# Hybrid encoder step with product-key experts: three tile groups of three instead of four, and one expert value row of each pair on VectorE instead of one or two

## The chip, the cores and the metric

The kernel runs on one core of one Trainium2 chip. Its engines are TensorE (PE in the profile, its weight loads PEld), VectorE (DVE), ScalarE (ACT), GpSimd (POOL) and SyncE (SP); POOL issues the gathers of expert rows, SP all other transfers. The metric is device time in microseconds, lower is better. Everything is float32.

## The reference

One layer is computed for 1024 prompt tokens and 64 sample tokens. A combined projection feeds three branches (gated linear attention, forgetting attention over all earlier tokens, cross-attention into 256 memory tokens); they are gated, projected and added to x. Then each token retrieves experts, 8 heads of 16:

```python
q = (xb @ w_q).reshape(blk, PEER_HEADS, 2, PEER_DHALF)
s = einsum('thpc,hpkc->thpk', q, sub_keys)          # two sides of 128 scores a head
s1, i1 = top_k(s[:, :, 0], 16); s2, i2 = top_k(s[:, :, 1], 16)
top, pos = top_k((s1[..., :, None] + s2[..., None, :]).reshape(blk, 8, 256), 16)
idx = take_along_axis(cidx, pos, axis=-1)           # cidx = i1 * 128 + i2
g = softmax(top, axis=-1)
a = gelu(einsum('thkd,td->thk', take(u_tab, idx), xb))
out = einsum('thk,thkd->td', g * a, take(v_tab, idx))
```

## The kernel before

Tokens lie in nine tiles: 0 to 7 of 128 prompt tokens and tile 8 of 64 sample tokens. A front, computed for a group of tiles at once, so that each weight is read once for a group, consists of: `in_prep` (load x, norm, transpose), `in_unit` (24 units for three tiles: 8 column chunks of the input projection by tiles, each 8 matmuls of 451 columns, stored to DRAM), `mix` and `fox` (the mixers of one tile after another; `fox` is a head of forgetting attention over the tile's block and all blocks before it), `past` (the sample's cache), `gate` (24 units, 8 column blocks by 3 branches, each 8 + 4 matmuls as wide as the group's tokens), `out` (output projection, residual, second norm, transpose) and `sco` (all heads' key scores, 4 column blocks by tiles, stored to DRAM). A column block k of the scores holds the heads 2k and 2k + 1. The score weights themselves are the product of two inputs and are made once, in the `pre` steps beside the first front, with the keys and values of the prompt's memory.

The experts of a tile are worked off in pairs of rows: 64 pairs for a prompt tile (8 heads, 8 pairs each), 32 for tile 8, 544 in all. For one pair GpSimd gathers two slots of a ring of 8 (`ring`; a slot is a row of u and of v, 8 KB a token, 1 MB for 128 tokens), three pairs ahead. VectorE forms two dots over 1024 (`dot`, L1700). ScalarE applies gelu and the softmax weight (`weigh`, L1344 and L1347). The value row is then added in one of two ways: on TensorE, as two matmuls of 512 columns with a diagonal of the weights (`diag`, L1355; L1181) summed in PSUM `p_y`; or on VectorE ("apart"), as one scalar_tensor_tensor into `ysb` (L1716), after the next pair's dots. A slot is free for the next gather when its row has been added. VectorE also picks the next head's experts, spread over a head's pairs (`pick`).

The order is a list, `PLAN`, of (expert step, front steps beside it): the fronts of group g + 1 are spread over the pairs of group g in proportion to hand-set costs. All engines follow it, each in order; SP and TensorE take a row's front steps ahead of its pair, VectorE and ScalarE the pair first and the projection, gate and score steps after the next pair. Which rows go to VectorE stands in a table, `APART`: none for the last group's tiles; both for a pair beside which the list has an `in_unit`, `gate`, `out` or `sco` step (a long pair; not for the first pair of a tile); else one. In all 166 pairs have both rows there, 66 of them in the 192 pairs of tiles 3 to 5.

The lines that matter most:

```python
GROUPS = ([0], [1, 2], [3, 4, 5], [6, 7, 8])
...
            two = long and not (r == 0 and q == 0)
            rows.append(() if i >= GROUPS[-1][0] else (0, 1) if two else (1,))
...
    m_w = [rcube(8192 + n * 4096, DT, 512) for n in range(2)]
    skT = rcube(8192, 16, NK)
    wq = [rflat[:, 10240 + k * 1024:11264 + k * 1024] for k in range(3)]
    rw = [rcube(13312 + k * 1024, DT, NK) for k in range(2)]
```

The last lines are places in the ring that the `pre` steps use before the first gather.

Of the kernel before, what the change touches and what calls it, by code (L numbers as in the profile page):

```python
# [170 lines left out]


PLAN = make_plan()


def rows_apart():


    rows = []
    for expert, beside in PLAN:  # L180
        if expert and expert[0] == "pair":
            _, i, r, q = expert
            long = any(step[0] in ("in_unit", "gate", "out", "sco") for step in beside)
            two = long and not (r == 0 and q == 0)
            rows.append(() if i >= GROUPS[-1][0] else (0, 1) if two else (1,))
    return rows


APART = rows_apart()
APART_BEFORE = [sum(len(x) for x in APART[:n]) for n in range(len(APART) + 1)]  # L190
SUMMED_BEFORE = [sum(len(x) < PAIR for x in APART[:n]) for n in range(len(APART) + 1)]


def apart(n):

    return APART[n]


def apart_before(n):
    return APART_BEFORE[n]  # L200


def summed_before(n):

    return SUMMED_BEFORE[n]

# [82 lines left out]

# [1621 lines left out]
```

## Time and profile before

| | us |
|---|---|
| median of 2 runs | 4309.84 |
| fastest and slowest of them | 4307.49, 4312.18 |
| the profiled execution's own time | 4316.36 |
| its span in the trace | 4314.6 |

| engine | busy us | share of the span |
|---|---|---|
| TensorE | 3156.9 | 73% |
| VectorE | 3013.9 | 70% |
| ScalarE | 1514.2 | 35% |
| GpSimd | 1223.6 | 28% |

The transfers move 1471.5 MB, 341 GB/s over the span. No engine is busy throughout, so shares of the whole span say little; the page is read by stages, cut at the first dot of the tile with which each begins, and within a stage by the kind of front step that stands beside the pairs.

### The profile page before, as it was taken

How to read it: one execution, taken by the hardware profiler on the slowest of the kernel's cores; microseconds unless marked ns; L12 is line 12 of the kernel's file. 1: busy time of each engine (PE TensorE's matmuls, PEld its weight loads, DVE VectorE, ACT ScalarE, POOL GpSimd, SP SyncE). 2: the span in 40 equal slices, each digit the busy share in tenths (PEclk: the TensorE clock that was granted, in tenths of full speed). 3: DMA queues.
4: the chain of work that ended last, by engine and by line, in shares of the span. 5: the costliest groups of instructions: out<-in, count | busy, mean ns of one | idle time of the engine just before them, and what ended most of it. 6: DMA issues, size and time to landing. Idle time of an engine off the chain costs nothing. (4 is left out here: it accounts for less than half of the span.)

```text
span 4314.6 us, 32736 instructions
## 1 busy us (share of the span) xinstructions
PE 3156.9 (73%) x9555; PEld 1655.2 (38%) x9555; DVE 3013.9 (70%) x6215; ACT 1514.2 (35%) x3513; POOL 1223.6 (28%) x1122
## 2 busy tenths in 40 slices
PE   5785866985967769977676767658867667777767
PEld 2572345831434445532232444325532222222222
DVE  0213665767877769868897887768868977667687
ACT  1211154423136645422322654434432233333333
POOL 0001111223321222323343222242323444444433
PEclk9897967986977789988798777669978899999999
DMA  4767856989986788989999888788979999999998
GB/s 166 268 222 288 355 191 229 378 335 392 410 319 226 277 313 353 388 321 419 372 412 378 301 305 322 271 334 354 401 303 408 401 414 421 421 415 412 408 372 370
DMA packets 277896, 1471.50 MB, mean 341 GB/s; under 512 B 40581, under 2 KB 91781, under 8 KB 127125
## 3 DMA queue, kind: packets, MB, share of 16 engines
q0 software_dynamic: 156672, 1140.92, 66.5%
q1 hardware_dynamic: 121044, 328.49, 20.4%
q8 instruction: 76, 1.25, 0.1%
q14 instruction: 104, 0.84, 0.1%
HBM read 1408.90 MB, written 60.40 MB: 341 GB/s over the span
## 5 line engine op out<-in xcount | busy, mean ns | idle before, releaser
L1815 POOL DMA_INDIRECT c_ring<-in_uv,l_idx x1088 | 1216.7, 1118 | 3067.6 <-DVE l_ysb L1716 1858.0
L1181 PE MATMUL c_p_y<-c_ring,l_diag 128*128 128x512 f32 (+1 forms) x2152 | 1234.0, 717 | 546.1 <-ACT l_diag L1355 537.5
L1700 DVE CUSTOM_DVE_ANT_0 c_ring<-c_ring,l_h_cur 128x1024 f32<-128x1024 f32 x1088 | 1302.4, 1220 | 353.9 <-DMA c_ring<-in_uv,l_idx 346.0
L1181 PEld LDWEIGHTS c_p_y<-c_ring,l_diag 128*128 128x128 f32 (+1 forms) x2152 | 432.3, 216 | 1207.2 <-ACT l_diag L1355 757.9
L1344 ACT ACTIVATE l_gel<-l_dots 128x2 f32<-128x2 f32 x544 | 110.7, 203 | 1730.7 <-DVE l_dots L1700 1729.4
L1716 DVE SCALAR_TENSOR_TENSOR l_ysb<-c_ring,l_wgt,l_ysb 128x1024 f32<-128x1024 f32 x550 | 705.0, 1282 | 15.1
L1344 ACT ACT_TABLE_LOAD x207 | 265.6, 1283 | 61.2 <-DVE l_dots L1700 57.8
L1347 ACT ACTIVATE l_wgt<-l_gel,l_gw 128x1 f32<-128x1 f32 x1088 | 261.3, 287 | 18.0
L874 PE MATMUL c_PB<-c_area 128*128 128x451 f32 (+1 forms) x576 | 227.0, 549 | 0.9 <-DMA c_area<-in_w_in 0.9
L874 PE MATMUL c_PC<-c_area 128*128 128x451 f32 (+1 forms) x576 | 223.1, 542 | 1.7 <-DMA c_area<-in_w_in 1.7
L1086 PE MATMUL c_PA<-c_area 128*128 128x128 f32 (+3 forms) x512 | 133.2, 417 | 86.4 <-DMA c_area<-hT_sp 58.0
L1355 ACT ACTIVATE l_diag<-c_ident,l_wgt 128x128 f32<-128x128 f32 x474 | 176.4, 397 | 11.3
L874 PEld LDWEIGHTS c_PB<-c_area 128*128 128x128 f32 (+1 forms) x576 | 106.9, 187 | 120.6 <-issue 117.6
L874 PEld LDWEIGHTS c_PC<-c_area 128*128 128x128 f32 (+1 forms) x576 | 105.1, 184 | 118.2 <-issue 114.5
L1086 PEld LDWEIGHTS c_PA<-c_area 128*128 128x128 f32 x512 | 94.4, 205 | 125.5 <-issue 93.9
L1131 PE MATMUL c_PA<-c_area 128*128 128x512 f32 (+1 forms) x288 | 134.0, 625 | 7.0 <-ACT c_area L1310 6.9
L1026 PE MATMUL c_PC<-c_ident,c_area 128*128 128x128 f32 (+2 forms) x328 | 65.6, 315 | 89.1 <-ACT c_area L1288 45.7
L1131 PE MATMUL c_PB<-c_area 128*128 128x512 f32 (+1 forms) x288 | 127.0, 597 | 2.4 <-DMA c_area<-rw_sp 2.4
L1086 PE MATMUL c_PC<-c_area 128*128 128x128 f32 (+3 forms) x512 | 124.9, 398 | 0.0
L1086 PE MATMUL c_PB<-c_area 128*128 128x128 f32 (+3 forms) x512 | 124.6, 397 | 0.0
L1114 PE MATMUL c_PA<-c_area 128*128 128x512 f32 (+1 forms) x192 | 93.5, 645 | 33.1 <-DMA c_area<-in_w_out 23.2
L1086 PEld LDWEIGHTS c_PC<-c_area 128*128 128x128 f32 x512 | 89.6, 194 | 34.8 <-issue 5.3
(275 smaller groups left out, 3628.4 us busy)
## 6 DMA issues: line engine op xcount, KB each, us to landing
c_area<-in_w_gb SPq DMA_DIRECT2D x32, 2304.0 KB, 11.7
c_area<-in_w_in SPq DMA_DIRECT2D x32, 1804.0 KB, 11.4
c_area<-rw_sp SPq DMA_DIRECT2D x16, 2048.0 KB, 11.9
c_ring<-in_uv,l_idx POOLq DMA_INDIRECT x1088, 10.4
c_area<-in_w_out SPq DMA_DIRECT2D x8, 2048.0 KB, 16.2
proj<-c_area SPq DMA_DIRECT2D x64, 225.5 KB, 7.6
c_area<-proj SPq DMA_DIRECT2D x8, 1288.0 KB, 5.7
c_area<-in_x_all SPq DMA_DIRECT2D x16, 512.0 KB, 17.2
```

The source lines that it names most:

```text
L874: ins = mm_(banks[2 + u % 4][:T, :PW], hT_in[:, dt, j * 128:j * 128 + T], w[:, dt * PW:(dt + 1) * PW], start=dt == 0, stop=dt == DT - 1)
L1026: ins = tr_(PC[:widths[b], (b % 4) * 128:(b % 4) * 128 + T], prob[h % 2][:T, b * 128:b * 128 + widths[b]], c.ident[:T, :T])
L1086: mm_(ps[:, 0:N], w[:, at:at + 128], g_hT[:, e, 0:N], start=e == 0, stop=e == DT - 1)
L1114: ins = mm_((PA, PB)[j % 2][:T, half * 512:(half + 1) * 512], mixT[:, dt, j * 128:j * 128 + T], w[:, dt * 512:(dt + 1) * 512], start=dt == ...
L1131: ins = mm_(banks[v % 4][:T, :], hT_out[:, dt, j * 128:j * 128 + T], w[:, dt * 512:(dt + 1) * 512], start=dt == 0, stop=dt == DT - 1)
L1181: ins = mm_(p_y[:T, e * 512:(e + 1) * 512], diag[:, j, :T], ring[:, j, D + e * 512:D + (e + 1) * 512], start=r == 0 and q == 0 and k == 0, ...
L1344: a_(gel[:, c0:c0 + PAIR], dots[:, c0:c0 + PAIR], ACT.Gelu).then_inc(s_ae, 1)
L1347: ins = nc.scalar.mul(wgt[:, c0 + k:c0 + k + 1], gel[:, c0 + k:c0 + k + 1], gw[:, head % 3, c0 + k:c0 + k + 1])
L1355: ins = nc.scalar.mul(diag[:, (n * PAIR + k) % RING, :T], unit[:, :T], wgt[:, c0 + k:c0 + k + 1])
L1700: ins = nc.vector.tensor_tensor_reduce(out=ring[:, j, 0:D], in0=ring[:, j, 0:D], in1=h_cur[i % 2][:, :], scale=1.0, scalar=0.0, op0=ALU.mu ...
L1716: nc.vector.scalar_tensor_tensor(out=y[:T, :], in0=ring[:T, j, D:2 * D], scalar=wgt[:T, col:col + 1], in1=y[:T, :], op0=ALU.mult, op1=ALU. ...
L1815: nc.gpsimd.indirect_dma_start(out=ring[:, j, :], out_offset=None, in_=t_in["uv"][:, :], in_offset=bass.IndirectOffsetOnAxis(ap=idx[:, hea ...
```

## The change

There are three groups of three tiles. The first front now makes tiles 0 to 2 with no pair beside it, up to the first column block of their scores; its last nine steps (`sco` of blocks 1 to 3) move beside the first pairs. Then the 192 pairs of tiles 0 to 2 stand beside the front of 3 to 5, and the 192 of 3 to 5 beside the front of 6 to 8, in the same order of steps as before. Of each pair of the first two groups VectorE adds one row and TensorE the other; the last group stays on TensorE. A head's scores are loaded as soon as their own unit is stored. The loads for `pre` are issued two steps earlier, `pre` stands two steps later (beside the 24 units), and the score weights are stored in four pieces of 2 MB instead of sixteen of 512 KB.

```diff
-GROUPS = ([0], [1, 2], [3, 4, 5], [6, 7, 8])
+GROUPS = ([0, 1, 2], [3, 4, 5], [6, 7, 8])
...
+def apart(n):
+    return ALL_PAIRS[n][0] < GROUPS[-1][0]
+
+def apart_before(n):
+    return sum(apart(k) for k in range(n))
...
-    plan = [(None, [s]) for s, _ in front_steps(0)]
+    front = front_steps(0)
+    late = 3 * len(GROUPS[0])
+    first, rest = front[:-late], front[-late:]
+    plan = [(None, [s]) for s, _ in first]
     for e in range(PRE_STEPS):
-        at = e if e < 8 else e + 2
-        plan[at] = (("pre", e), plan[at][1])
+        plan[e + 2] = (("pre", e), plan[e + 2][1])
...
-        ahead = front_steps(g + 1) if g + 1 < len(GROUPS) else []
+        ahead = (rest if g == 0 else []) + (front_steps(g + 1) if g + 1 < len(GROUPS) else [])
...
-    wq = [rflat[:, 10240 + k * 1024:11264 + k * 1024] for k in range(3)]
-    rw = [rcube(13312 + k * 1024, DT, NK) for k in range(2)]
+    wq = [rflat[:, at:at + 1024] for at in (14336, 15360, 5120)]
+    rw = [rcube(at, DT, 4 * NK) for at in (1024, 10240)]
+
+    def rw_place(r):
+        return rw[r // 4 % 2][:, :, r % 4 * NK:(r % 4 + 1) * NK]
...
+        def pre_loads():
+            sp.dma_start(m_x[:, :, :], t_in["mem"].rearrange("(a p) d -> p a d", p=128)).then_inc(s_pre, 16)
...
                 open_run(("in", g, 0))
+                if g == 0:
+                    pre_loads()
...
         def load_sc(n):
...
-            if r == 0 and i == first_of(g):
-                scores_stored(g)
+            v = sco_unit(g, r // 2, i - first_of(g))
+            sp.wait_ge(s_cput[v % 3], 16 * (v // 3 + 1))
...
-                sp.wait_ge(s_pe, e - 1)
-                dst = rw_sp[(r - 1) // 4].rearrange("p (a b) -> p a b", a=DT)
-                sp.dma_start(dst[:, :, ((r - 1) % 4) * 128:((r - 1) % 4 + 1) * 128], rw[(r - 1) % 2][:, :, :])\
-                    .then_inc(s_rw[(r - 1) % 2], 16)
+                if r % 4 == 0:
+                    sp.wait_ge(s_pe, e - 1)
+                    n = r // 4 - 1
+                    sp.dma_start(rw_sp[n], rw[n % 2][:, :, :].rearrange("p a b -> p (a b)")).then_inc(s_rw[n % 2], 16)
...
-            rows_here = [k for k in range(PAIR) if k not in apart(n)]
-            if not rows_here:
-                return
             pe.wait_ge(s_diag, n + 1)
-            for k in rows_here:
+            for k in range(1 if apart(n) else PAIR):
...
         def values(n):
-            if n < 0:
+            if n < 0 or not apart(n):
                 return
...
-            T, y = width_of(i), ysb[i % 2]
-            for m_, k in enumerate(apart(n)):
-                j, col, done = (n * PAIR + k) % RING, q * PAIR + k, apart_before(n) + m_
+            T, j, col = width_of(i), (n * PAIR + 1) % RING, q * PAIR + 1
...
             if n >= RING // PAIR:
-                if summed_before(n - RING // PAIR + 1):
-                    pool.wait_ge(s_vdone, summed_before(n - RING // PAIR + 1))
+                pool.wait_ge(s_vdone, n - RING // PAIR + 1)
                 if apart(n - RING // PAIR):
                     pool.wait_ge(s_vapart, apart_before(n - RING // PAIR + 1))
```

How this moves instructions is seen at three places. First TensorE near the end of the first front's input projection (451 columns), where the `pre` steps for the score weights (`c_p_y<-c_ring`) stand, and the start of the first mixer (16x128 and after). Before:

```order
L874 MATMUL c_PB<-c_area 128x451 x8
L1165 MATMUL c_p_y<-c_ring 128x128 x8
L874 MATMUL c_PC<-c_area 128x451 x16
L1165 MATMUL c_p_y<-c_ring 128x128 x8
L892 MATMUL c_PC<-c_ident,c_area 16x128
L1165 MATMUL c_p_y<-c_ring 128x128 x8
L899 MATMUL c_PC<-c_wa,c_area 128x256
L1165 MATMUL c_p_y<-c_ring 128x128 x8
L905 MATMUL c_PB<-c_ident,c_area 128x128 x4
```

After (line numbers differ by 16):

```order
L858 MATMUL c_PC<-c_area 128x451 x8
L1149 MATMUL c_p_y<-c_ring 128x128 x8
L858 MATMUL c_PC<-c_area 128x451 x8
L1149 MATMUL c_p_y<-c_ring 128x128 x8
L858 MATMUL c_PB<-c_area 128x451 x16
L858 MATMUL c_PC<-c_area 128x451 x16
L876 MATMUL c_PC<-c_ident,c_area 16x128
L883 MATMUL c_PC<-c_wa,c_area 128x256
```

The score-weight steps, which stood between the mixer's matmuls, now all stand between units of the projection, one behind each, and nothing stands between the matmuls of the mixer.

Second TensorE in the gate of tiles 6 to 8 (320 columns), beside the pairs of tiles 3 to 5, whose value rows are `c_p_y<-c_ring,l_diag`. Before:

```order
L1089 MATMUL c_PC<-c_area 128x320 x4
L1086 MATMUL c_PA<-c_area 128x320 x8
L1089 MATMUL c_PA<-c_area 128x320 x4
L1181 MATMUL c_p_y<-c_ring,l_diag 128x512 x2
L1086 MATMUL c_PB<-c_area 128x320 x8
L1089 MATMUL c_PB<-c_area 128x320 x4
L1086 MATMUL c_PC<-c_area 128x320 x8
L1089 MATMUL c_PC<-c_area 128x320 x4
L1181 MATMUL c_p_y<-c_ring,l_diag 128x512 x2
L1086 MATMUL c_PA<-c_area 128x320 x8
```

After:

```order
L1162 MATMUL c_p_y<-c_ring,l_diag 128x512 x2
L1070 MATMUL c_PA<-c_area 128x320 x8
L1073 MATMUL c_PA<-c_area 128x320 x4
L1162 MATMUL c_p_y<-c_ring,l_diag 128x512 x4
L1070 MATMUL c_PB<-c_area 128x320 x8
L1073 MATMUL c_PB<-c_area 128x320 x4
L1162 MATMUL c_p_y<-c_ring,l_diag 128x512 x2
L1070 MATMUL c_PC<-c_area 128x320 x8
L1073 MATMUL c_PC<-c_area 128x320 x4
L1162 MATMUL c_p_y<-c_ring,l_diag 128x512 x4
```

Each unit of 8 + 4 matmuls is now followed by the value row of the pair beside it (two matmuls, or four where the next pair has no gate unit); before, a pair with a gate unit had none.

Third SP at the end of the first front: score weights (`rw_sp`) in, scores (`sc_sp`) out, then the first heads' scores (`l_sc`) in. Before:

```order
L540 DMA c_area<-rw_sp 128x4096
L749 DMA sc_sp<-c_area 128x512
L540 DMA c_area<-rw_sp 128x4096
L749 DMA sc_sp<-c_area 128x512
L533 DMA c_area<-in_w_in 128x3608
L749 DMA sc_sp<-c_area 128x512
L533 DMA c_area<-in_w_in 128x3608
L749 DMA sc_sp<-c_area 128x512
L756 DMA l_sc<-sc_sp 128x256 x2
L763 DMA l_h_cur<-h_sp 128x1024
```

After:

```order
L521 DMA c_area<-rw_sp 128x4096 x2
L731 DMA x<-c_area 128x1024
L733 DMA h_sp<-c_area 128x1024
L744 DMA sc_sp<-c_area 128x512 x2
L521 DMA c_area<-rw_sp 128x4096
L744 DMA sc_sp<-c_area 128x512
L751 DMA l_sc<-sc_sp 128x256 x2
L758 DMA l_h_cur<-h_sp 128x1024
L766 DMA l_ysb<-x 128x1024
L744 DMA sc_sp<-c_area 128x512
```

Before, four stores of scores stood ahead of the first load of scores, those of all heads of tile 0. Now three stand there, the first column block of three tiles, and the next block's stores follow the loads.

## Rows read from the trace of the kernel before

**Rows 1.** Stage windows: length; PE, PEld, DVE, ACT, POOL busy; clock, DMA share, GB/s.

```profile
0.00:401.40 401.40, 266.80 (x1339) 191.44 (x1339) 68.90 (x171) 64.05 (x128) 9.71 (x31) 0.88 0.64 226
401.40:1050.50 649.10, 492.69 (x1631) 304.59 (x1631) 422.22 (x826) 227.13 (x476) 135.73 (x128) 0.82 0.81 314
1050.50:2089.90 1039.40, 802.95 (x2438) 436.27 (x2438) 810.58 (x1556) 417.30 (x856) 280.89 (x256) 0.84 0.87 339
2089.90:3472.70 1382.80, 981.09 (x2866) 497.78 (x2867) 1120.03 (x2192) 519.08 (x1153) 450.65 (x384) 0.81 0.90 351
3472.70:4314.60 841.90, 613.41 (x1284) 225.10 (x1284) 592.13 (x1473) 286.66 (x900) 346.57 (x324) 0.97 0.99 404
```

**Rows 2.** Windows of the third stage: projection, mixers, gate, scores.

```profile
1073.60:1232.30 158.70, 150.84 (x396) 75.44 (x396) 140.24 (x250) 32.30 (x95) 56.29 (x46) 0.97 0.99 405
1232.30:1582.70 350.40, 248.38 (x1025) 159.92 (x1026) 256.14 (x545) 203.48 (x385) 71.30 (x71) 0.75 0.73 264
1582.70:1817.00 234.30, 203.94 (x611) 117.07 (x610) 189.41 (x351) 103.15 (x183) 64.07 (x61) 0.93 0.91 361
...
1906.20:1994.50 88.30, 84.74 (x193) 37.27 (x194) 75.77 (x124) 17.37 (x52) 27.32 (x26) 0.98 1.00 402
```

**Rows 3.** Windows of the fourth stage: projection, mixers, gate, output, scores.

```profile
2119.00:2340.30 221.30, 181.54 (x424) 76.57 (x423) 196.57 (x359) 47.41 (x148) 89.51 (x70) 0.91 1.00 403
2340.30:2881.00 540.70, 368.07 (x1345) 204.87 (x1344) 418.82 (x882) 262.59 (x539) 164.35 (x137) 0.74 0.83 307
2881.00:3153.60 272.60, 203.54 (x639) 128.27 (x637) 224.12 (x410) 112.51 (x216) 79.72 (x77) 0.87 0.92 370
3153.60:3268.40 114.80, 64.16 (x142) 26.08 (x142) 76.46 (x150) 31.71 (x68) 26.95 (x26) 0.75 0.82 325
3268.40:3385.70 117.30, 99.55 (x213) 38.93 (x213) 105.46 (x190) 25.87 (x82) 46.29 (x39) 0.92 0.99 394
```

**Rows 4.** Windows of the front: projection, mixer, heads, gate, output, first pick.

```profile
52.00:144.00 92.00, 84.73 (x241) 43.43 (x240) 6.38 (x11) 8.93 (x14) 0.00 (x0) 0.96 0.57 201
154.40:192.00 37.60, 33.79 (x239) 30.02 (x240) 19.22 (x42) 20.02 (x34) 0.00 (x0) 0.84 0.73 231
192.00:236.00 44.00, 25.16 (x151) 23.27 (x149) 12.52 (x27) 11.99 (x34) 0.00 (x0) 0.73 0.64 209
246.30:318.50 72.20, 68.90 (x576) 67.59 (x576) 11.31 (x40) 6.65 (x24) 0.00 (x0) 0.96 0.61 226
318.50:341.70 23.20, 16.07 (x40) 7.49 (x41) 2.91 (x4) 3.74 (x5) 0.00 (x0) 0.91 0.92 336
375.30:401.40 26.10, 0.03 (x1) 0.00 (x0) 9.63 (x38) 0.40 (x2) 4.61 (x5) 0.56 0.69 243
```

**Rows 5.** Groups by line, whole span: busy us, mean ns | idle before us.

```profile
L1181 PE MATMUL c_p_y<-c_ring,l_diag 128*128 128x512 f32 (+1 forms) x2152 | 1234.0, 717 | 546.1 <-ACT l_diag L1355 537.5 <-DVE l_ysb L1727 8.2
...
L1716 DVE SCALAR_TENSOR_TENSOR l_ysb<-c_ring,l_wgt,l_ysb 128x1024 f32<-128x1024 f32 x550 | 705.0, 1282 | 15.1
...
L1165 PE MATMUL c_p_y<-c_ring 128*128 128x128 f32 x256 | 42.8, 336 | 25.6 <-ACT c_ring L1388 10.3 <-DVE c_ring L1774 9.3 <-DMA c_ring<-in_w_qT 6.0
```

**Rows 6.** Timeline of TensorE in the front, two heads in a row: start, length.

```profile
229.62 0.33 PE L1026 MATMUL c_PC<-c_ident,c_area 128*128 128x128 f32 x1 [1.84 <-ACT c_area L1288]
...
231.38 0.33 PE L1026 MATMUL c_PC<-c_ident,c_area 128*128 128x128 f32 x1 [1.04 <-ACT c_area L1288]
```

**Rows 7.** Groups by shape in the gate of the third stage, TensorE.

```profile
L1086 PE MATMUL c_PB<-c_area 128*128 128x384 f32 x128 | 42.6, 486 | 0.0
```

**Rows 8.** DMA issues of the weights: count, KB each, us to landing.

```profile
c_area<-in_w_gb SPq DMA_DIRECT2D x32, 2304.0 KB, 11.7
c_area<-in_w_in SPq DMA_DIRECT2D x32, 1804.0 KB, 11.4
c_area<-rw_sp SPq DMA_DIRECT2D x16, 2048.0 KB, 11.9
```

**Rows 9.** Waits in the gate of the fourth stage: us, times, longest.

```profile
POOL c_ring L1815 <- DVE l_ysb L1716: 166.7, 35, 26.3
```

More of the change, by code:

```diff
@@ L170, in make_plan @@
     return plan
[L173 to L205, printed above, removed]
 class Scope:
@@ L562, in load_x @@
             sp.dma_start(xt[t % 2][:width_of(t), :], t_in["x_all"][rows(t), :]).then_inc(s_x[t % 2], 16)
+        def pre_loads():
+            sp.dma_start(m_x[:, :, :], t_in["mem"].rearrange("(a p) d -> p a d", p=128)).then_inc(s_pre, 16)
+            for n in range(2):
+                sp.dma_start(m_w[n][:, :, :], t_in["w_kv"][:, n * 512:(n + 1) * 512].rearrange(
+                    "(a p) n -> p a n", p=128)).then_inc(s_pkv, 16)
+            for dst, src, n in ((m_g[:, :], t_in["mem_g_in"], D), (m_gk[:, :], t_in["mem_g_k"], MD),
+                                (wa2[:, :], t_in["gla_w_a2"][0], None), (ba_bc[:, :], t_in["gla_b_a"], 256),
+                                (go_bc[:, :], t_in["gla_g_out"], GDV), (bf_bc[:, :], t_in["fox_b_f"], FH),
+                                (gq_bc[:, :], t_in["fox_g_q"], FD), (gk_bc[:, :], t_in["fox_g_k"], FD),
+                                (gm_bc[:, :], t_in["mem_g_q"], MD)):
+                sp.dma_start(dst, src if n is None else src[0:1, :].broadcast_to([128, n])).then_inc(s_pre, 16)
         def in_prep(g, p):
@@ L1191, in _ @@
     def _(act):
-        n_chain, n_weigh = [0], [0]
+        n_chain = [0]
         def link(ins):
@@ L1348, in weigh @@
                                     gw[:, head % 3, c0 + k:c0 + k + 1])
-            rows_here = [k for k in range(PAIR) if k not in apart(n)]
-            if rows_here:
-                n_weigh[0] += 1
-                ins.then_inc(s_ae, 1)
-                act.wait_ge(s_ae, n_weigh[0])
-                for k in rows_here:
-                    ins = nc.scalar.mul(diag[:, (n * PAIR + k) % RING, :T], unit[:, :T], wgt[:, c0 + k:c0 + k + 1])
+            ins.then_inc(s_ae, 1)
+            act.wait_ge(s_ae, n_e + 2)
+            for k in range(1 if apart(n) else PAIR):
+                ins = nc.scalar.mul(diag[:, (n * PAIR + k) % RING, :T], unit[:, :T], wgt[:, c0 + k:c0 + k + 1])
             ins.then_inc(s_diag, 1)
@@ L1705, in values @@
         def values(n):
-            if n < 0:
+            if n < 0 or not apart(n):
                 return
             i, r, q = ALL_PAIRS[n]
-            T, y = width_of(i), ysb[i % 2]
-            for m_, k in enumerate(apart(n)):
-                j, col, done = (n * PAIR + k) % RING, q * PAIR + k, apart_before(n) + m_
+            T, j, col = width_of(i), (n * PAIR + 1) % RING, q * PAIR + 1
+            if r == 0 and q == 0:
                 dve.wait_ge(s_xres, 16 * (i + 1))
-                if done:
-                    dve.wait_ge(s_vapart, done)
-                dve.wait_ge(s_diag, n + 1)
-                nc.vector.scalar_tensor_tensor(out=y[:T, :], in0=ring[:T, j, D:2 * D], scalar=wgt[:T, col:col + 1],
-                                               in1=y[:T, :], op0=ALU.mult, op1=ALU.add).then_inc(s_vapart, 1)
+            if n:
+                dve.wait_ge(s_vapart, apart_before(n))
+            dve.wait_ge(s_diag, n + 1)
+            y = ysb[i % 2]
+            nc.vector.scalar_tensor_tensor(out=y[:T, :], in0=ring[:T, j, D:2 * D], scalar=wgt[:T, col:col + 1],
+                                           in1=y[:T, :], op0=ALU.mult, op1=ALU.add).then_inc(s_vapart, 1)
         def finish(i):
```

32 lines of the change are left out of this document (11 added, 21 removed).

## The prediction

> **What bounds the kernel now.** First the windows by stage [rows 1]: the front of tile 0 alone until the first expert dot (401.4 us), then the expert pairs of tile 0 beside the front of tiles 1 and 2 (649.1 us, 64 pairs), of tiles 1 and 2 beside the front of 3 to 5 (1039.4, 128 pairs), of 3 to 5 beside the front of 6 to 8 (1382.8, 192 pairs), and of 6 to 8 with nothing beside them (841.9, 160 pairs, 5.26 us each). The reader is to see the DMA share: 0.99 in the last stage, 0.90, 0.87 and 0.81 in the shared stages, 0.64 in the front. The expert gathers are the floor, and what is lost is lost where a front keeps the transfers from running. Then the phases inside two shared stages [rows 2, 3]: where a front's input projection runs, the DMA share is 0.99 to 1.00 and TensorE is at 0.95 and 0.82 of the window; in the mixers the transfers fall to 0.73 and 0.83; in gate and output they stand between. So three things are late by turns: transfers, TensorE in the matmul phases, and the mixers' chains. Last the first 401 us piece by piece [rows 4], because the change lengthens just that piece.
>
> **The front alone, now of three tiles.** It is built from rows of one tile, to the first dot.
> Loads and first norm: tile 0's first projection starts at 52.0 [rows 4]; now three tiles must be normed before it and the third x is queued behind the early loads: 54.
> Input projection: 24 units instead of 8. In the third stage 24 units and little else are 150.8 us of TensorE [rows 2]: 150 us, 6.25 each. The memory and score-weight steps run between them: in 52 to 144 TensorE is busy 84.7 us, of which 8 units are 50, so 35 us of such steps; the score weights' 16 steps hold 256 instructions in 42.8 us [rows 5], about 2 us each at the better clock, of which some 13 come later in the trace of before, 26 us. Together 211; idle 7 us as in that window (92.0 - 84.7): 218.
> Then 10 us of storing and loading back (144.0 to 154.4).
> Mixers: tile 0 took 81.6 us (37.6 + 44.0) with 13 score-weight steps among it. Where none is left, heads follow each other in 1.76 us (229.62 to 231.38) [rows 6], so eight are 16 where that window shows 44 with its ending of 4. I take 32 + 16 + 4 = 52 for tile 0 (37.6 less the 6 us in which the chain visibly stands behind such steps) and 55 and 60 for tiles 1 and 2, whose heads see one and two blocks more: 167. Bounds: 3 x 46 (13 steps of 2.7 us gone) and 3 x 81.6.
> Gate: 10.3 us of loading before it (236.0 to 246.3), 3 more for three tiles of h; 24 units of 384 columns, each 1.5 x 42.6 / 8 = 8.0 us (128 instructions are the 8 long matmuls of 8 units, each with 4 more) [rows 7]: 205 with the load.
> Output: 23.2 us for one tile [rows 4], of which TensorE works 16.1; the next tile's matmuls stand behind the transposes that wait for the norm, so little overlaps: 3 x 22 = 66.
> Scores: three units of 33.6 / 4 = 8.4 us at most (341.7 to 375.3): 23. SP, in order, stores all three tiles' first scores before it loads any, so that first loading and picking stays near 26.1 us [rows 4]: 24.
> Sum 54 + 218 + 10 + 167 + 205 + 66 + 23 + 24 = **767**, against 401.4. Bounds 738 and 845, from the mixers' two.
> The early mem loads, the 4 large stores in place of 16, and the new places in the ring I put at nothing: they lie under 218 us of matmuls in which the DMA share was 0.57 [rows 4]; without that cover they would cost the 7 us of idle again.
>
> **Pairs of tiles 0 to 2 beside the front of 3 to 5.** Before, this front stood beside 128 pairs; now 192, and nine score units of the first front come ahead of it. The list spreads it as: 14 pairs with scores, 3 with norms, 33 projection, 53 mixer, 43 gate, 11 output, 19 scores, 16 bare. Each at the nearest row: scores 14 x 6.8 (88.3 us for 13 pairs in the third stage [rows 2]; the fourth gives 5.9 a pair [rows 3]) = 97; norms 29 (2089.9 to 2119.0); projection 221.3 - 2 x 5.26 = 211 [rows 3]; mixers 350.4 [rows 2] for 36 pairs plus 17 more at 4.1 (between 3.8 and 4.7, the two ways to split 350.4 and 540.7 into steps and pairs) = 420; gate 272.6 + 5 x 5.26 = 299; output 114.8 - 5.26 = 110; scores 117.3 - 5.26 = 112; bare 87 (3385.7 to 3472.7). Sum 1365, and 6 for the first pairs, whose ring fills while SP waits for scores of the second column block: SP then holds back the next score weights, for which TensorE waits, up to 10 us.
>
> **One value row instead of two.** In these two shared stages a long pair had two rows on VectorE; now one, and TensorE gets the other: 66 pairs in the stage of tiles 3 to 5 (24 projection, 23 gate, 7 output, 12 scores). A VectorE row is 1.28 us; a TensorE row is 1234.0 us / 538 (four instructions each) = 2.3 [rows 5], and 613.4 us / 320 rows = 1.9 in the bare last stage [rows 1], the nearer one. I take 1.9.
> Projection: TensorE's 181.5 + 24 x 1.9 = 227 is over the window's 221.3 [rows 3]; where it was pressed before it reached 0.95 [rows 2], so 239: +18. Scores: 99.6 + 12 x 1.9 = 122, at 0.96 127: +10. Gate: 203.5 + 23 x 1.9 = 247 of 272.6, output 64.2 + 13 of 114.8: hidden behind the chain through VectorE and ScalarE, which loses 30 x 1.28 us of rows; I take nothing, bounds -43 (the DMA floor) and +57 (30 x 1.9). Rounded **+25** for this stage. For the stage of tiles 0 to 2, whose phases carry no more per pair, **+20**.
>
> **Bytes.** Fewer weights are read: 8 gate loads of 2304 KB, 8 of 1804, 4 of 2048 [rows 8] and 2 output loads of 2 MB, 46 MB. They are in the sum already, as fewer phases.
>
> **Sum.** 767 + (1365 + 6 + 20) + (1383 + 25) + 842 = 4408 us of span against 4314.6: +93. The profiled execution took 4316.4 (1.8 about its span); the runs' median is 6.5 lower, so 4309.8 + 93 = **4403 us**, 2.2% slower. The front's 366 us more and the 1391 - 1039 = 352 us more for the next stage outweigh the 649 us of the stage that goes. A measurement of this kernel tells about 2% from no change (4223.6 to 4396.0), so this lies at the edge.
>
> **Rivals.**
> A, not slower: VectorE was what held the ring. In the fourth stage's gate phase gathers waited 166.7 us for a value row on VectorE, 35 times [rows 9]. One row fewer frees a slot 1.28 us sooner, and gate and output rise to full transfers: 0.92 x 272.6 = 251 and 0.82 x 114.8 = 94, 43 us in each shared stage. 4403 - 86 = 4317. Against: TensorE takes the other row, in order behind a unit of 6 to 8 us, and the slot waits for both. It decides from a gate DMA share of 0.97 on.
> B, slower: TensorE becomes the bound of the gate phases too, its row waiting for ScalarE's weights and the next gate unit waiting behind it: 47 x 1.9 = 89 us, 4492. It decides when TensorE's share there passes 0.95 (0.87 and 0.75 now [rows 2, 3]).
> C, faster: transfers are the only bound. Then 46 MB less at the last stage's 404 GB/s [rows 1] is 114 us, and the longer front is won back in denser shared stages: 4196. Against: the front's share of 0.64, and shared stages that do not reach 0.91.
> The Trainium skill, "DMA: Bandwidth & Descriptors", section "Specifications", gives about 358 GB/s as the limit of HBM for one core; by it the shared stages' 339 and 351 would be nearly full and the saving 129 us, but the trace's last stage disagrees with 404.
> D, slower: the mixers alone keep the old pace. With no score-weight matmuls between them TensorE idles at every head, and its clock, 0.73 in the window of heads against 0.96 in the gate [rows 4], falls towards its lower level of 1.2 of 2.4 GHz: three tiles at 81.6 instead of 55.7, +78, 4481.
> The Trainium skill, "TensorE: Matmul & The Clock Gate", section "HAM oscillation — how this bites in real kernels", says the same of engines that wait between groups of matmuls, that they fall back to the half clock each time; the 0.73 agrees, and by it D's figure would be the sum.
>
> **How the numbers follow.** Forecast (4360 to 4445) 0.52, of which 0.30 lies above 4396; A 0.22, B 0.12, C 0.04, D 0.10. Slower by over 2%: 0.30 + 0.12 + 0.10 = 0.52; within 2%: 0.22 + 0.22 = 0.44; faster 0.04. The range leaves out C, A's lower half and the far end of B and D: 4310 to 4485.
>
> **What would show it.** The first dot near 767 us, with the projections ending near 272 and the mixers near 450; the stage of tiles 0 to 2 near 1391 us at a DMA share of 0.87 to 0.90; the next near 1408, its projection phase near 240 us with TensorE at 0.95, its gate phase near 273 with VectorE under 0.75; the last still 842. The prediction is wrong if the first dot comes before 700 us, or if the stage of tiles 3 to 5 gets shorter with a row moved off VectorE.

## The result

The changed kernel takes 4367.10 us, the median of 2 runs (4366.07 to 4368.13), against 4309.84: a ratio of 1.0133, interval [1.0089, 1.0176]. The forecast was 4403 us, in a range of 4310 to 4485: 93 us more than before, where 57 were measured. The profiled execution took 4366.07, its span 4364.3, so 49.7 more than before.

The windows by stage of the profile after (columns as in [rows 1]; front, tiles 0 to 2, tiles 3 to 5, last):

```profile
0.00:785.40 785.40, 608.89 (x2153) 375.30 (x2153) 144.64 (x309) 144.69 (x274) 9.86 (x31) 0.87 0.35 127
785.40:2151.40 1366.00, 1078.43 (x3078) 551.45 (x3079) 1029.37 (x2103) 546.67 (x1220) 425.02 (x384) 0.88 0.92 365
2151.40:3520.10 1368.70, 1061.49 (x3130) 534.95 (x3131) 1038.09 (x2125) 545.98 (x1219) 443.14 (x384) 0.85 0.90 354
3520.10:4364.30 844.20, 613.45 (x1284) 225.23 (x1283) 591.86 (x1473) 286.67 (x900) 351.57 (x324) 0.96 0.98 403
```

Against [rows 1] the front is 384.0 us longer; 1366.0 us stand in the place of 649.1 + 1039.4, which is 322.5 less; the stage of tiles 3 to 5 is 14.1 shorter, and that is the surprise; the last is 2.3 longer. Together that is +49.7.

| piece | forecast | measured | off by |
|---|---|---|---|
| front | 767 | 785.4 | +18 |
| tiles 0 to 2 | 1391 | 1366.0 | -25 |
| tiles 3 to 5 | 1408 | 1368.7 | -39 |
| last | 842 | 844.2 | +2 |

The front of after (these answer to [rows 4]): projection; mixers of tiles 0, 1 and 2; gate; output; scores with the first pick:

```profile
52.50:259.20 206.70, 203.84 (x722) 114.86 (x720) 21.21 (x28) 20.31 (x29) 0.00 (x0) 1.00 0.50 181
269.70:325.60 55.90, 34.47 (x180) 27.37 (x180) 24.12 (x61) 26.02 (x60) 0.00 (x0) 0.66 0.18 60
325.60:394.10 68.50, 44.12 (x220) 37.36 (x219) 25.18 (x61) 29.45 (x62) 0.00 (x0) 0.63 0.14 43
394.10:468.80 74.70, 51.84 (x243) 43.17 (x242) 26.25 (x61) 31.22 (x62) 0.00 (x0) 0.61 0.14 46
482.30:670.00 187.70, 187.68 (x576) 110.15 (x576) 21.12 (x38) 11.29 (x23) 0.00 (x0) 0.99 0.23 87
671.80:735.90 64.10, 49.72 (x120) 22.97 (x120) 8.02 (x9) 7.64 (x12) 0.00 (x0) 0.91 0.42 156
737.10:785.40 48.30, 29.98 (x64) 12.97 (x64) 9.62 (x37) 2.86 (x5) 4.73 (x5) 0.82 0.38 141
```

The mixers take 199.1 us where 167 were forecast (+32), the projection 206.7 for 218 (-11). The mixers' granted clock is 0.61 to 0.66, the projection's and the gate's 0.99 to 1.00.

In the stage of tiles 3 to 5, projection, mixers, gate, output and scores of after (to compare with [rows 3], line by line):

```profile
2180.80:2393.40 212.60, 207.10 (x505) 89.59 (x505) 168.61 (x337) 56.91 (x172) 82.68 (x70) 0.97 1.01 415
2393.40:2936.70 543.30, 367.64 (x1358) 203.50 (x1357) 417.90 (x880) 262.97 (x541) 163.41 (x137) 0.75 0.83 307
2936.70:3205.80 269.10, 231.26 (x731) 141.25 (x729) 194.81 (x389) 121.77 (x239) 80.19 (x78) 0.94 0.93 377
3205.80:3317.00 111.20, 74.69 (x168) 30.78 (x169) 67.48 (x142) 34.54 (x75) 24.95 (x25) 0.85 0.84 327
3317.00:3434.30 117.30, 114.22 (x257) 45.87 (x256) 91.76 (x178) 30.83 (x94) 47.34 (x39) 0.98 0.99 398
```

The projection is the line to read: 221.3 us became 212.6, TensorE rose from 181.5 to 207.1 us, VectorE fell from 196.6 to 168.6, the transfers went from 403 to 415 GB/s. A DMA share of 1.00 before was not the most the transfers could give. The window is cut by pairs: after, TensorE has 368 of the 384 instructions of its projection units in it, before 377, so part of its last unit now falls into the mixers' window; from the first to the last of these instructions it is 221.7 us before (2121.2 to 2342.9) and 217.3 after (2183.0 to 2400.3).

The value rows on TensorE in that window, before and after (four instructions to a row):

```profile
L1181 PE MATMUL c_p_y<-c_ring,l_diag 128*128 128x512 f32 x47 | 34.9, 884 | 39.8 <-ACT l_diag L1355 39.8
```
```profile
L1162 PE MATMUL c_p_y<-c_ring,l_diag 128*128 128x512 f32 x137 | 67.7, 626 | 5.5 <-ACT l_diag L1333 5.5
```

90 instructions more cost 32.8 us, 1.46 for a row, and the mean of one fell from 884 to 626 ns while the granted clock rose from 0.91 to 0.97.

Three waits of that window before (2119.0 to 2340.3; us in total, times, longest):

```profile
POOL c_ring L1815 <- DVE l_ysb L1716: 112.0, 27, 11.0
...
DVE c_ring L1700 <- DMA c_ring<-in_uv,l_idx: 19.9, 13, 4.6
POOL c_ring L1815 <- PE c_p_y L1181: 15.8, 4, 5.6
```

and after (2180.8 to 2393.4):

```profile
POOL c_ring L1792 <- DVE l_ysb L1694: 83.1, 21, 11.4
...
POOL c_ring L1792 <- PE c_p_y L1162: 41.8, 11, 5.3
DVE c_ring L1678 <- DMA c_ring<-in_uv,l_idx: 40.5, 27, 3.9
```

Of the gate, to compare with [rows 9], gathers that wait for TensorE before (2881.0 to 3153.6), then both waits after (2936.7 to 3205.8):

```profile
POOL c_ring L1815 <- PE c_p_y L1181: 19.1, 4, 6.0
```
```profile
POOL c_ring L1792 <- DVE l_ysb L1694: 114.3, 28, 6.6
...
POOL c_ring L1792 <- PE c_p_y L1162: 67.2, 11, 26.1
```

In the projection gathers wait less for a VectorE row to free their slot, and VectorE waits more for data: the phase has moved towards the transfers. In the gate the waits for VectorE fell from 166.7 to 114.3 us, but the waits for TensorE rose from 19.1 to 67.2, and only 3.5 us came of it. The output is 3.6 us shorter, the scores as long as before.

In the stage of tiles 0 to 2, projection, mixers, gate and scores of tiles 3 to 5:

```profile
915.80:1121.90 206.10, 203.59 (x519) 98.23 (x520) 161.33 (x330) 55.23 (x162) 75.51 (x65) 0.99 1.00 415
1121.90:1533.00 411.10, 279.76 (x1108) 171.13 (x1106) 331.41 (x694) 235.45 (x469) 110.63 (x105) 0.78 0.84 311
1533.00:1835.30 302.30, 268.31 (x752) 143.80 (x752) 225.31 (x462) 131.57 (x263) 98.62 (x88) 0.95 0.93 380
...
1939.50:2056.20 116.70, 113.91 (x260) 49.94 (x261) 89.04 (x174) 29.81 (x91) 43.30 (x38) 0.99 1.01 417
```

The forecast's terms before the row shift were 211, 420, 299 and 112: each within 9 us of these windows, which hold the row shift too. The terms beside them were further off: the pairs beside the first front's scores took 85.0 us (785.4 to 870.4) for 97, those beside the norms (`in_prep`) 45.4 (870.4 to 915.8) for 29. TensorE is busy for 0.99 of the projection and 0.98 of the scores, past the 0.95 and 0.96 that the prediction took for its limit.

The groups by line of the page after, as in [rows 5]:

```profile
L1162 PE MATMUL c_p_y<-c_ring,l_diag 128*128 128x512 f32 (+1 forms) x2816 | 1484.0, 667 | 488.9 <-ACT l_diag L1333 479.5
...
L1694 DVE SCALAR_TENSOR_TENSOR l_ysb<-c_ring,l_wgt,l_ysb 128x1024 f32<-128x1024 f32 x384 | 492.2, 1282 | 0.0
```

550 - 384 = 166 rows moved. They cost TensorE 250.0 us, 1.5 each, and relieved VectorE of 212.8 us.

### The profile page after: what moved, and what is told of

Read it like the earlier page. It is cut to its first block, busy times and chain, and to the rows that moved or that the text cites. A ratio compares the mean times of both kernels' runs of the same rounds, so it can differ in the third digit from the quotient of the medians.

```text
span 4364.3 us, 32586 instructions
## 1 busy us (share of the span) xinstructions
PE 3362.3 (77%) x9643; PEld 1686.9 (39%) x9643; DVE 2804.0 (64%) x6009; ACT 1524.0 (35%) x3613; POOL 1229.6 (28%) x1122
## 3 DMA queue, kind: packets, MB, share of 16 engines
q8 instruction: 76, 1.25, 0.1%
## 4 chain that ended last, share of the span: by engine, by line
PE 32%; DMA 28%; DVE 21%; issue 8%; ACT 7%; POOL 2%; SPq 1%; POOLq 0%; DVEq 0%; ACTq 0%
DMA c_ring<-in_uv,l_idx 23%; PE c_p_y L1162 8%; DVE c_ring L1678 8%; DVE l_ysb L1694 4%; PE c_PB L858 3%; PE c_PC L858 3%; POOL c_ring L1792 2%; PE c_PA L1115 2%; PE c_PA L1098 2%; PE c_PB L1070 1%; PE c_PA L1070 1%; PE c_PC L1070 1%; DMA c_area<-in_w_out 1%; ACT l_diag L1333 1%; ACT l_wgt L1328 1%
## 5 line engine op out<-in xcount | busy, mean ns | idle before, releaser
L1162 PE MATMUL c_p_y<-c_ring,l_diag 128*128 128x512 f32 (+1 forms) x2816 | 1484.0, 667 | 488.9 <-ACT l_diag L1333 479.5
L1162 PEld LDWEIGHTS c_p_y<-c_ring,l_diag 128*128 128x128 f32 (+1 forms) x2816 | 540.0, 203 | 1271.9 <-ACT l_diag L1333 691.1
L1694 DVE SCALAR_TENSOR_TENSOR l_ysb<-c_ring,l_wgt,l_ysb 128x1024 f32<-128x1024 f32 x384 | 492.2, 1282 | 0.0
L1325 ACT ACT_TABLE_LOAD x186 | 238.6, 1283 | 67.7 <-DVE l_dots L1678 64.6
L1333 ACT ACTIVATE l_diag<-c_ident,l_wgt 128x128 f32<-128x128 f32 x640 | 243.1, 399 | 16.7
L1070 PE MATMUL c_PA<-c_area 128*128 128x384 f32 (+1 forms) x384 | 127.9, 489 | 58.3 <-issue 44.9
L1070 PE MATMUL c_PB<-c_area 128*128 128x384 f32 (+1 forms) x384 | 122.7, 473 | 0.0
L1070 PE MATMUL c_PC<-c_area 128*128 128x384 f32 (+1 forms) x384 | 120.9, 468 | 0.0
L1070 PEld LDWEIGHTS c_PA<-c_area 128*128 128x128 f32 x384 | 76.4, 200 | 111.0 <-issue 73.1
L1010 PEld LDWEIGHTS c_PC<-c_ident,c_area 128*128 128x128 f32 (+2 forms) x328 | 44.9, 168 | 170.6 <-ACT c_area L1269 80.9
```

What stands on the lines that cost most here:

```text
L1010: ins = tr_(PC[:widths[b], (b % 4) * 128:(b % 4) * 128 + T], prob[h % 2][:T, b * 128:b * 128 + widths[b]], c.ident[:T, :T])
L1070: mm_(ps[:, 0:N], w[:, at:at + 128], g_hT[:, e, 0:N], start=e == 0, stop=e == DT - 1)
L1162: ins = mm_(p_y[:T, e * 512:(e + 1) * 512], diag[:, j, :T], ring[:, j, D + e * 512:D + (e + 1) * 512], start=r == 0 and q == 0 and k == 0, ...
L1325: a_(gel[:, c0:c0 + PAIR], dots[:, c0:c0 + PAIR], ACT.Gelu).then_inc(s_ae, 1)
L1333: ins = nc.scalar.mul(diag[:, (n * PAIR + k) % RING, :T], unit[:, :T], wgt[:, c0 + k:c0 + k + 1])
L1694: nc.vector.scalar_tensor_tensor(out=y[:T, :], in0=ring[:T, j, D:2 * D], scalar=wgt[:T, col:col + 1], in1=y[:T, :], op0=ALU.mult, op1=ALU. ...
```

## The experiments

Two questions were open: why a row moved to TensorE shortened the shared stages, and why the mixers of the front took 32 us too many. For the first, theory P is the prediction's (TensorE is pressed, a row added there lengthens the phase) and theory V its rival (with two rows in a long pair VectorE frees the slots late; TensorE has room). For the second, theory C blames TensorE's low clock, theory L the chain through ScalarE and VectorE.

**The two halves of the change apart.** The changed kernel with the row table of before:

```diff
-def apart(n):
...
-    return ALL_PAIRS[n][0] < GROUPS[-1][0]
...
+            two = long and not (r == 0 and q == 0)
+            rows.append(() if i >= GROUPS[-1][0] else (0, 1) if two else (1,))
```

> The changed kernel with the row rule of before: in pairs beside a projection, gate, output or score step both value rows on VectorE. Theory V (in long pairs VectorE with two rows was as late as the transfers, TensorE had room): the stage of tiles 3 to 5 goes from 1369 back to 1383 us, that of tiles 0 to 2 grows by about as much from 1366, in all 4367 + 28 = 4395 us. Theory P (the prediction's: TensorE is pressed in long pairs, a row there costs): both stages shrink, some 25 and 20 us, 4322 us. The front stays at 785 us by both.

Measured: 4386.35 us, ratio 1.0178 [1.0163, 1.0194]. Its stages of tiles 0 to 2 and 3 to 5, and the latter's projection:

```profile
785.00:2160.00 1375.00, 991.22 (x2782) 507.75 (x2782) 1119.98 (x2176) 516.75 (x1146) 431.58 (x384) 0.83 0.92 362
2160.00:3541.90 1381.90, 977.00 (x2866) 495.43 (x2866) 1120.61 (x2191) 518.87 (x1153) 445.41 (x384) 0.81 0.90 351
2189.50:2411.20 221.70, 181.86 (x428) 76.24 (x427) 196.82 (x359) 47.40 (x148) 87.34 (x70) 0.93 0.99 402
```

So the grouping alone costs 70.2 us of span (4384.8 against 4314.6), and the one row gives back 20.5: 9.0 in the first stage and 13.2 in the second, less 1.7 by which front and last stage differ. That is theory V in its sign; of its 28 us it gives 22 in the two stages.

One trace is one execution, so the size needs the others. In the eight traces of this document with one row on VectorE beside tiles 3 to 5 and no load added there, the 35 pairs of this projection take 212.6 to 215.9 us, the gate 265.8 to 270.1 and the stage 1360.8 to 1372.4; in the two with two rows it is 221.3 and 221.7, 272.6 and 275.2, 1382.8 and 1381.9. The stage of tiles 0 to 2 takes 1363.7 to 1369.9 in the seven traces that have it with one row and the same front steps beside it, and 1375.0 here. All lie apart, the projection most clearly.

**The row rule without the grouping**, in all shared stages of the kernel before, then only for tiles 3 to 5:

```diff
-            two = long and not (r == 0 and q == 0)
+            two = False
```
```diff
-            two = long and not (r == 0 and q == 0)
+            two = long and not (r == 0 and q == 0) and i < 3
```

> The kernel before with one row of each pair on VectorE in all stages but the last, none with two. By both theories the stages of tile 0 (TensorE at 0.98 to 1.00 beside projection and scores) and of tiles 1 and 2 (0.95) get longer, 16 and 35 such pairs at up to 1.9 us and part of the gate's, together 60 to 95 us. Theory V: the stage of tiles 3 to 5 goes from 1383 to 1369; in all 4355 to 4390 us. Theory P: it goes to 1408; 4395 to 4430 us.

> The kernel before with the one-row rule in the stage of tiles 3 to 5 alone. Theory V: that stage at 1369, the rest as before, 4296 us, 0.3% faster than before. Theory P: 1408 and 4335 us, 0.6% slower.

Measured: 4399.73 us, ratio 1.0208 [1.0192, 1.0223], and 4298.69 us, ratio 0.9971 [0.9959, 0.9982]. The projection phases of the first: beside tile 0, beside tiles 1 and 2, beside 3 to 5:

```profile
410.10:517.00 106.90, 105.71 (x274) 52.43 (x273) 51.02 (x109) 23.55 (x58) 20.39 (x18) 0.96 0.89 339
1112.10:1292.90 180.80, 180.67 (x464) 88.79 (x465) 111.91 (x227) 41.55 (x117) 51.49 (x44) 0.98 0.92 352
2216.70:2432.60 215.90, 208.55 (x509) 89.63 (x508) 168.65 (x336) 56.91 (x172) 81.58 (x70) 0.98 1.01 411
```

Where there are more units than pairs (16 beside 10 pairs, 24 beside 23), theory P holds: TensorE is busy throughout, the transfers fall to 352 GB/s, and 180.8 us stand for the 158.7 of [rows 2]. Those stages lost 43 and 59 us, more than the 60 to 95 together that both theories expected; by them the whole time came out among theory P's 4395 to 4430 us. Where there are fewer units than pairs (24 beside 35), theory V holds: the stage of tiles 3 to 5 takes 1372.4 us, 10.4 less than before, where theory P had 1408. The same rule has both signs in one kernel. The second version takes only the good half and is faster than the kernel before, by 0.3%, and than the changed one: its stage of tiles 3 to 5 takes 1365.7 us.

**No row on VectorE**, the changed kernel with all value rows on TensorE:

```diff
-    return ALL_PAIRS[n][0] < GROUPS[-1][0]
+    return False
```

> The changed kernel with all value rows on TensorE, which finds where TensorE does become the bound. In the stage of tiles 3 to 5 its demand in the projection is 206 + 35 x 1.9 = 272 against 213 us, in the gate 231 + 72 = 303 against 269, in the scores 114 + 38 = 152 against 117: some +130 us a stage and little in the mixers, 4367 + 260 = 4630 us by theory P's arithmetic. If VectorE's rows hold the mixers back too (their gathers wait for value rows there most), the mixers get shorter by up to 60 us a stage: 4510 us.

Measured: 4597.04 us, ratio 1.0674 [1.0657, 1.0690]. Projection and mixers of the stage of tiles 3 to 5:

```profile
2313.30:2568.70 255.40, 255.28 (x631) 112.65 (x632) 126.90 (x302) 69.03 (x208) 73.89 (x69) 1.00 0.91 343
2568.70:3103.50 534.80, 433.26 (x1641) 237.07 (x1640) 337.20 (x812) 283.71 (x608) 151.70 (x137) 0.89 0.85 311
```

One row further and TensorE is the bound, busy for all of the 255.4 us. That is the state which the prediction gave to one row. The whole time lies between the two that were expected, nearer to theory P's arithmetic. In the mixers VectorE loses 80.7 us of work and TensorE gains 65.6, and they take 534.8 us, where the eight traces with one row have 535.5 to 543.4: hardly shorter. Both engines' loads changed here at once, so the run does not show what either alone is worth there.

**VectorE loaded again.** To see whether it was VectorE's time that counted and not the row's place, an operation that nothing needs was put behind the value row of each of the 66 long pairs of tiles 3 to 5, first on 128 partitions, then on one:

```diff
...
+            if (i, r, q) in padded:
+                h = h_cur[i % 2]
+                linked(nc.vector.scalar_tensor_tensor(out=spare[:T, :], in0=h[:T, 16:], scalar=wgt[:T, col:col + 1],
+                                                      in1=h[:T, 16:], op0=ALU.mult, op1=ALU.add))
```
```diff
-                linked(nc.vector.scalar_tensor_tensor(out=spare[:T, :], in0=h[:T, 16:], scalar=wgt[:T, col:col + 1],
+                linked(nc.vector.scalar_tensor_tensor(out=spare[:1, :], in0=h[:1, 16:], scalar=wgt[:1, col:col + 1],
```

> The changed kernel with a scalar_tensor_tensor of 1008 columns more on VectorE, on data that nothing else needs, behind the value row of each of the 66 long pairs of tiles 3 to 5: VectorE's load as with two rows, TensorE's as with one. Theory V (VectorE's time in those pairs held them): the stage goes from 1369 to 1383 us or more. If instead where the row is added decides (slots that come free sooner when two engines share a pair): it stays near 1369.

> As in spare_vector_row, VectorE gets one unneeded scalar_tensor_tensor of 1008 columns in each of the 66 long pairs of tiles 3 to 5, but on one partition instead of 128: it takes VectorE about as long (some 1.26 us each) and moves 1/128 of the data. In spare_vector_row the projection phase of that stage went from 212.6 to 221.5 us and its transfers from 415 to 403 GB/s. If VectorE's time is what holds the ring (theory V), the phase is again near 221 us at 403 GB/s and the stage near 1376 us. If it is what the instruction moves through SBUF, beside the gathers that land there, the phase stays near 213 us at 415 GB/s and the stage near 1369.

Measured: 4376.23 us, ratio 1.0155 [1.0125, 1.0185], and 4379.45 us, ratio 1.0151 [1.0109, 1.0193]. The projection of tiles 3 to 5's stage, of the one and of the other:

```profile
2181.80:2403.30 221.50, 212.85 (x515) 90.86 (x515) 196.82 (x360) 57.20 (x172) 88.42 (x71) 0.97 1.00 403
```
```profile
2181.40:2401.70 220.30, 212.04 (x515) 90.50 (x514) 196.44 (x359) 57.26 (x172) 88.37 (x71) 0.97 1.00 405
```

VectorE is back at 196.8 and 196.4 us and the phase at 221.5 and 220.3, the length it had before, though the value row stayed on TensorE. On one partition, where 1/128 of the data moves and the operation takes 1.25 us for 1.26, it is nearly the same: what counts is VectorE's time, not its traffic. VectorE's wait for landing rows is back as well, at the 19.9 us of before; first run:

```profile
DVE c_ring L1681 <- DMA c_ring<-in_uv,l_idx: 19.8, 15, 4.1
```

The gather instruction on GpSimd also takes longer where VectorE has more to do (mean 1288 ns before, 1190 after, 1265 in both of these runs). It is not what lengthens the phase: then VectorE would wait longer for its rows, and it waits half as long as after.

The stage as a whole rose by 7.4 us (1376.1) and 10.2 (1378.9), not by the 14 or more that theory V had for the first run, and little beyond the 1360.8 to 1372.4 of the traces without this load. The gate goes back to 272.1 and 272.7 us. So the cause is shown for the projection and, less sharply, for the gate, not for all of the stage's 13.2 us.

**The mixers of the front.** First, 15 score-weight steps back between the mixers' steps:

```diff
-        plan[e + 2] = (("pre", e), plan[e + 2][1])
+        at = e + 2 if e < 8 else 30 + 3 * (e - 8)
+        plan[at] = (("pre", e), plan[at][1])
```

> The changed kernel with 15 of the score-weight steps moved from between the first front's projection units to between the mixer steps of tiles 0 to 2, where before had 13 of them. The projection falls by 15 x 2 = 30 us, from 206.7. Theory C (the mixers' 199 us, 32 more than forecast, come from TensorE at the low clock, 0.61 to 0.66, because nothing fills it): fillers raise the clock, the mixers grow by under 15 us and the first dot comes near 770 instead of 785 us. Theory L (they come from the chain through ScalarE and VectorE, and every filler stands in its way, as the 81.6 us of one tile before show): the mixers grow by 30 us or more, and the first dot is at 785 or later. In all 4350 by C, 4367 to 4385 by L.

Then matmuls that nothing needs behind each mixer step of the first front, 4 and 3, and fewer, 2 and 1:

```diff
+        def filled(step, count):
+            def run(t, *rest):
+                step(t, *rest)
+                if t in GROUPS[0]:
+                    pe.wait_ge(s_pe, 21)
+                    for _ in range(count):
+                        mm_(p_y[:, 0:128], c.ident[:, :], c.ident[:, :], start=True, stop=True)
+            return run
...
-        walk({"in_prep": in_prep, "in_unit": in_unit_, "mix": mix, "fox": fox,
+        walk({"in_prep": in_prep, "in_unit": in_unit_, "mix": filled(mix, 4), "fox": filled(fox, 3),
```

> The changed kernel, with unneeded matmuls of 128 columns behind every mixer step of the first front: 4 behind each mix step, 3 behind each step of a head, 210 in all, some 69 us of TensorE at 0.33 us each, where TensorE is idle for about 74 us of 199. In the changed kernel these mixers run at a granted clock of 0.61 to 0.66. If that clock makes them long (theory C, rival D of the prediction), the filler raises it, TensorE's own matmuls there, 125 us, shrink towards 85, and the mixers get shorter in spite of the work added: some 170 to 190 us, first dot 755 to 775. If the chain through ScalarE and VectorE makes them long (theory L), the filler only stands in its way: 205 to 230 us, first dot 790 to 815. The stages behind the front stay as they are.

> As mixers_filled with less than half of the filler: 2 unneeded matmuls behind each mix step and 1 behind each step of a head, 90 in place of 210. There 67.7 us of filler were added to TensorE in the three mixers, its own matmuls shrank from 130.4 to 93.9 us as the granted clock rose from 0.63 to 0.80, and the mixers took 197.3 us for 199.1. Here some 29 us are added. If TensorE's own matmuls lie on the path and the clock rises part of the way (theory C), the mixers get shorter than with either, 180 to 192 us, first dot 768 to 780. If what sets the mixers is the chain through ScalarE and VectorE and TensorE's matmuls lie beside it (theory L), they stay at 196 to 200 us, first dot 783 to 788.

Measured: 4359.05 us, ratio 1.0112 [1.0082, 1.0142]; 4354.38 us, ratio 1.0101 [1.0055, 1.0146]; 4364.46 us, ratio 1.0116 [1.0085, 1.0147]. First dots: 780.6, 787.0 and 792.2 us. The three mixers of after, of the score weights between them, of the full filler and of the smaller one:

```profile
269.70:468.80 199.10, 130.44 (x641) 107.90 (x641) 75.54 (x183) 86.69 (x181) 0.00 (x0) 0.63 0.15 49
```
```profile
246.20:464.20 218.00, 158.68 (x865) 138.26 (x865) 84.57 (x191) 92.45 (x188) 0.00 (x0) 0.70 0.32 113
```
```profile
273.40:470.70 197.30, 161.54 (x1053) 142.45 (x1053) 75.56 (x183) 87.34 (x183) 0.00 (x0) 0.80 0.15 51
```
```profile
272.20:475.80 203.60, 158.30 (x817) 133.40 (x817) 75.55 (x183) 87.13 (x182) 0.00 (x0) 0.66 0.15 49
```

None of the three fits C or L as they were written. The full filler holds 67.7 us of TensorE, so the mixers' own matmuls shrank from 130.4 to 93.9 as the clock rose to 0.80, and the mixers got no longer. The smaller filler holds 42.0, the clock barely moved (0.66), and the mixers took 4.5 us more; the heavier load was quicker than the lighter by 6.3. The own matmuls fell here as well, to 116.3, so not all of the shrinking is the clock's. In seven traces with these mixers as they are they take 199.1 to 201.8 us, so 197.3 and 203.6 lie just outside. That points to the clock as a cost there, and TensorE has room for some 68 us of work at no cost; but no load that was tried made the mixers shorter by more than 2 us. Score weights between them make the mixers 18.9 us longer and the projection 23 shorter (it ends at about 236 us instead of 259.2): a gain of 4.8 in the first dot. The medians of the three, 3 to 13 us under that of after, do not tell them apart: each run's own executions spread by 16 to 24 us.

**Two smaller terms.** All 12 score units in the front, and the loads for the prompt's memory two rows later:

```diff
-    late = 3 * len(GROUPS[0])
-    first, rest = front[:-late], front[-late:]
+    first, rest = front, []
```
```diff
-                if g == 0:
-                    pre_loads()
...
+            if e == 0:
+                pre_loads()
```

> The changed kernel with all 12 score units of the first front before the first pair. The front grows by 9 x 7.5 = 67 us to 852; the 14 pairs that stood beside them (85 us) cost 5.3 each without, 74: -11, and the other steps spread over more pairs. 4367 + 50 = 4420 us. If the nine units were in the way of pairs rather than hidden behind transfers, the 14 pairs shrink by more and it is nearer 4390.

> The changed kernel with the loads for the memory's keys and values issued by SP with the first of their steps, two rows later than in the change. Put at nothing in the prediction. If nothing: within 3 us of 4367. If the early issue matters (the third x waits behind 10 MB of loads in the change, and would come before them here, while the memory steps start later): up to 10 us either way.

Measured: 4391.46 us, ratio 1.0185 [1.0155, 1.0214], and 4368.35 us, ratio 1.0124 [1.0100, 1.0149]. In the first the first dot comes at 853.3 us, 67.9 later, and the stage behind it takes 1337.1, 28.9 less: in these two pieces moving nine score units beside the pairs is worth 39 us. In the whole span it is 29.2, the stage of tiles 3 to 5, where nothing was changed, being 7.9 shorter in this trace, and 24 in the medians; 50 were expected. 18.7 of the 28.9 lie in the norms, whose three pairs took 45.4 us in the changed kernel and 26.7 here:

```profile
870.40:915.80 45.40, 15.29 (x41) 7.22 (x39) 18.68 (x39) 15.86 (x29) 7.97 (x8) 0.66 0.80 312
```
```profile
853.30:880.00 26.70, 12.53 (x35) 6.62 (x36) 19.89 (x50) 17.06 (x30) 6.82 (x7) 0.61 0.87 360
```

The early loads are worth nothing that these runs show (first dot 787.8 for 785.4), as the prediction had them.

## Why the prediction was right in its sum and wrong in a step

**The time** lies in the range. The forecast gave 0.52 to more than 2% slower; 1.3% were measured.

**The grouping** was right. The longer front outweighs the stage that goes: +384.0 - 322.5, and with the row rule of before +70.2 us of span in all. The prediction's terms without its +20 and +25 sum to 4363 us of span; the run with two rows took 4384.8, the difference being the front (+18) and the first stage (1375.0 for 1371). Two slips in the sum change little: 14 x 6.8 is 95 and not 97, and eight heads at 1.76 us are 14 and not 16.

**The front.** Gate with its load (201.2 for 205), output (64.1 for 66) and scores with pick (48.3 for 47) came as worked out; the projection was forecast 11 us too long, having been given 7 us of idle and dearer score-weight steps. The mixers were mis-sized: 52, 55 and 60 forecast, 55.9, 68.5 and 74.7 measured. The first is nearly right; what one and two more blocks of keys add is 12.6 and 18.8 us, not 3 and 8, and TensorE's own busy time grows by 9.7 and 17.4 of it, at a clock of 0.63 and 0.61. Rival D named a cause that is there (clock 0.61 to 0.66), but a price, 245 us in all, that is too high: 199.1 lies well inside the bounds of 138 and 245.

The Trainium skill, "TensorE: Matmul & The Clock Gate", section "HAM oscillation — how this bites in real kernels", describes a kernel whose TensorE waits for transfers between groups of matmuls and falls back to the half clock each time. The 0.61 to 0.66 here, between waits for other engines, agree, and so does the 0.80 once the gaps were filled. With the filler in place the mixers were 1.8 us shorter; what the higher clock would be worth without it no run shows.

**One value row instead of two** is the step that failed, in its sign: +20 and +25 us were forecast, -9.0 and -13.2 measured with the two halves apart. In the stage of tiles 3 to 5 it had +18 for the projection and +10 for the scores; the one got 8.7 us shorter, the other stayed at 117.3. Two links of it were wrong. The price of a TensorE row, 1.9 us, came from the last stage; in the projection window of tiles 3 to 5 a row more cost 1.46, at a clock of 0.97 instead of 0.91, with which the rows that were there got cheaper as well, and in the gate TensorE grew by 27.7 us for 23 rows, 1.2 each. With 1.46 the same sum gives 181.5 + 24 x 1.46 = 217 us, under the window's 221.3. And the ceiling of 0.95, by which 217 would still be 228, was no ceiling, as 0.97 to 1.00 shows. What was overlooked is VectorE: its 196.6 us of that window's 221.3 and 19.9 more waiting for landings leave it 4.8 free, and the gathers waited 112.0 us for its rows. By the prediction's own test (the stage gets shorter with a row moved off VectorE) it is wrong in this step, though the time fell into the range.

**Rivals.** A had the mechanism, VectorE holding the ring, but put it in the gate and the output, where 3.5 us of 21.6 and 3.6 of 20.8 came; the gate's DMA share stayed at 0.93, under A's 0.97. It acted most in the projection, 8.7 us, which A left out. B did not come: TensorE's share of the gate is 0.89 and 0.86, under B's 0.95; it comes near (0.94) when no row stays on VectorE, where the gate of tiles 3 to 5's stage takes 306.8 us. C, transfers as the only bound, is out: 48 MB fewer bytes, and 49.7 us more of span.

The Trainium skill, "DMA: Bandwidth & Descriptors", has in its section "Bandwidth" a measured 425 GB/s for a core that streams alone. The windows of 415 and 417 GB/s come near it. So the 358 which the prediction weighed, and the 404 that it priced bytes with, were no ceilings here.

**Errors that cancelled.** The front's +18 and the two stages' -64 leave -44 us of span, -36 of time. The failed step alone was off by 67 us (+45 forecast, -22 measured); that the time fell into the range is in part luck, the front's error going the other way, and in part the step being small beside the front.

**What stays open.** Which part of the mixers' extra 32 us is chain and which is clock was not separated: every load that raises the clock also stands in the chain. Why the gate gains so little from its relieved VectorE was read from the waits (they pass to TensorE's rows), not tried by itself. Why the norms beside the first pairs took 45.4 us was not tried either.

## What to carry to other kernels

Before moving work between two engines, add to each engine's busy time in the phase the time that it waits for data: whoever is left without slack may hold the ring, even where the transfers look full. The sum names a suspect and no more, for by it VectorE has only 3.5 us free after the change as well (168.6 + 40.5 of 212.6); loading the engine again with work that nothing needs decides. Price the moved work in the phase that takes it, not where it was measured by itself: here the fuller phase also ran at a higher clock, and a row cost 1.46 us instead of 1.9. A rule for splitting work belongs to a phase: here the same split gained 13 us beside 192 pairs and lost 43 and 59 beside 64 and 128.
